# Attention rows in a tile of their own, and five steps that change places in a hand-written order

## The chip, the cores and the metric

The kernel runs on the 8 cores of one Trainium2 chip. Each core has TensorE (PE in the profile), VectorE (DVE), ScalarE (ACT), GpSimd (POOL) and SyncE (SP, which issues all loads here), each with an instruction queue of its own, worked off in order; they meet through semaphores. The metric is the device time of one launch in microseconds, that of the slowest core. The cores don't exchange data, and each makes 64 of the 512 output rows.

## The reference, cut to what matters

One decoder layer (DEPTH is 1), sequence 512, width 1024, float32:

```python
h = rmsnorm(x, norm_mix_g[l])
z = h @ w_in[l] + b_in[l]
y_a = fox_attention(fq, fk, fv, ff) @ w_br_a[l]          # 8 heads, 64 wide, causal with forget bias
y_b = (cb * causal_dwconv(cc * cx, sc_conv_w[l])) @ w_br_b[l]
y_c = nsa_attention(nq, nkc, nvc, nks, nvs, nkw, nvw, ng, ...) @ w_br_c[l]
mix = sigmoid(ga) * y_a + sigmoid(gb) * y_b + sigmoid(gc) * y_c
x = x + mix @ w_o[l]
u, v = split(rmsnorm(x, norm_ffn_g[l]) @ w_up[l]); u = causal_dwconv(u, ffn_conv_w[l])
x = x + (silu(u) * v) @ w_down[l]; return rmsnorm(x, norm_final_g)

# nsa_attention: three branches over the same queries, mixed by gates
k_cmp, v_cmp = gelu(blk_k @ w1_k) @ w2_k, gelu(blk_v @ w1_v) @ w2_v   # 31 blocks of 32 keys
pc = masked_softmax(q @ k_cmp * scale - slopes * dist_c); o_c = pc @ v_cmp
# o_s: selected blocks (all 8 of 8 here), o_w: sliding window of 512
out = g0 * o_c + g1 * o_s + g2 * o_w
```

## The kernel before, in words

**Weights in units.** The weights come as about 80 units of 1 MB (128 x 2048 floats), each read by one load into a raw slot. For float32 accuracy from faster products a unit is split in two: ScalarE rounds it (`hi`, tiles `w_hi` and `hi_x`), VectorE subtracts (`lo`, tiles `w_lo`, `lo_x`, `lo_h`, `lo_more`), and TensorE makes three products of each part (`acc3`, L744 to L746). A load waits until the unit that had its slot is done (`unit_done`), a `hi` until the unit four places earlier in the list is done.

**The order.** `schedule()` writes one list of steps, `SCHED`, and each engine goes through that list and does its own part of every step. A unit `n` brings: its products (`unit`), the steps put `first`, the `hi` of unit n+4, the steps put `before`, one or more turns of the attention loop, the unit's evacuation (`evac`), the `lo` of unit n+3, and the steps put `after`. `put(where, unit, steps)` hangs a step on one of the three places. So a step that is hung elsewhere moves in the queues of all engines at once, and what is behind it in a queue waits with it.

**The attention loop.** 24 passes: passes 0 to 7 are the FoX heads, then for each NSA head one of the selected and one of the window branch (8 is `sel`, 9 is `win`). A turn does the transposes of pass i-2 (`tr`: TensorE L956 into a bank `turn`, VectorE copies it to `p_t`, L1525), the values of pass i-3 (`pv`, L1079, into bank `out0` or `out1`) and the scores of pass i (`sc`: TensorE L1057 and L1058, VectorE's masked maximum L1515, ScalarE's exponential L1248). Passes 0 to 8 write their values to `O[0]`; from pass 9 on the window branch writes to `O[1]`. `pv 8` waits on `o_free[0]`, `pv 9` on `o_free[1]`.

**Banks.** The two `turn` banks are handed out alternately in the order of the steps that use them (`T_ORD`): every `tr`, the turns `fo`, `nq`, `cp`, `cb`, the two compression products (`hk`, `hv`) and `cmp_tr`. So a moved step changes which bank its neighbours get, and whose copy they wait for.

**The steps around the change** (units 11 to 22 are nq 0, nq 1, cb 0, cb 1, cc 0, cc 1, cx 0, cx 1, gb0 0, gb0 1, gb1 0, gb1 1):
- `blocks`, `cmp_in`: VectorE lays keys and values out by blocks (`cz`), TensorE multiplies them by w1 (L1088, 16 products of 66 columns each for keys and values), ScalarE and VectorE add the halves and ScalarE makes the gelu; `cmp_out` is the product with w2.
- `cmp_sc`: TensorE's scores against the compressed keys (L1107), VectorE scales and masks, takes the maximum (L1604), subtracts (L1606), ScalarE makes the exponential (L1259), VectorE sums (L1609). `cmp_tr` is the transposes of these rows, `cmp_pv` (L1114) their values in `O[1]`, `out cmp` their scaling into `o_tok` (L1546 to L1550), which frees `o_free[1]`.
- `out fox` scales the FoX values into `o_tok` (L1535 to L1537) and frees `o_free[0]`; `turn fo` transposes these rows. `out nsa` adds the other two branches to `o_tok`, by way of `o_tmp`.
- `turn cp` transposes the convolution's input `cc_tok`, ScalarE copies it to `conv_in`, and GpSimd makes the three-tap convolution (L718 to L728: a product for the first tap, for the two others a product `conv_tap` and an add). `turn cb` transposes its gate, and VectorE multiplies (L1644) once GpSimd is done, waits for ScalarE's rounding and subtracts.

Of the kernel before, what the change touches and what calls it, by code (L numbers as in the profile page):

```python
# [21 lines left out]
P = 128  # L22
# [5 lines left out]
ROWS = OWN + HALO  # L28
# [125 lines left out]
def schedule():  # L154

    first, before, after = {}, {}, {}
# [6 lines left out]
    def put(where, u, *steps):  # L163
        n = u if isinstance(u, int) else UNIT_NO[u]
        where.setdefault(n, []).extend(steps)
# [3 lines left out]
    put(before, ("fv", 1), ("turn", "fq"))  # L169
    put(before, ("kt", 5), ("turn", "vs"), ("turn", "vw"))  # L170
    put(before, ("win", "nq", 0), ("blocks",))
    put(before, ("win", "nq", 1), ("cmp_in",))
    put(first, ("win", "cb", 0), ("turn", "nq"))
    put(first, ("win", "cb", 1), ("cmp_out",))
    put(before, ("win", "cc", 0), ("cmp_sc",))
    put(first, ("win", "cc", 1), ("cmp_tr",))
    put(first, ("win", "cx", 0), ("turn", "fo"), ("cmp_pv",), ("out", "cmp"))
    put(before, ("win", "gb0", 1), ("turn", "cp"))
    put(before, ("win", "gb1", 0), ("turn", "cb"))
    put(first, ("br", 1, 1), ("turn", "no"))  # L180
    put(first, ("br", 0, 1), ("turn", "m0"))
    put(first, ("wo", 0, 0), ("turn", "m1"))
# [29 lines left out]
    i, lows, highs = 0, HI_SLOTS, HI_SLOTS  # L212
# [107 lines left out]
A_ORD, S_ORD, T_ORD = bank_orders()  # L320


def build_program(nc):
# [24 lines left out]
    with ExitStack() as ctx:  # L348
# [392 lines left out]
        def _(pe):  # L741
# [207 lines left out]
            def turn(key, ready, src, n=4):  # L949

                b, which, uses = t_bank(key)
                pe.wait_ge(*ready)
                pe.wait_ge(early_loaded, 16 * 7)
                take(t_free, which, uses)
                for i in range(n):
                    op = pe.transpose(b[:, ROWS * i:ROWS * i + ROWS], src(i), ident[0:ROWS, 0:ROWS])  # L956
                op.then_inc(t_done, 1)
# [4 lines left out]
            for step in SCHED:  # L962
# [22 lines left out]
                elif kind == "turn":  # L985
                    w = step[1]
                    if w == "rs":

                        b, which, uses = t_bank(step)
                        pe.wait_ge(rs_done, 1)  # L990
                        pe.wait_ge(early_loaded, 16 * 7)
                        take(t_free, which, uses)
                        for t in range(QT):
                            op = pe.matmul(b[:, P * t:P * t + P], rstd_col[:, t:t + 1].to_broadcast([P, P]), ident[:, :], start=True, stop=True)
                        op.then_inc(t_done, 1)
                        pe.matmul(t_bank("ss")[0][:, WIN_AT:WIN_AT + ROWS], rstd_col[:, QT:QT + 1].to_broadcast([P, P]), ident[:, P - ROWS:P],
                                  start=True, stop=True).then_inc(win_wide, 1)
                    elif w in ("vs", "vw"):
                        n = ("vs", "vw").index(w)
                        b, which, uses = t_bank(step)  # L1000
                        pe.wait_ge(kv_done, KV_NO[w] - KV_NO["vs"] + 1)
                        pe.wait_ge(early_loaded, 16 * 7)
                        take(t_free, which, uses)
                        for t in range(QT):
                            op = pe.transpose(b[:, P * t:P * t + P], kv_t[:, n, P * t:P * t + P], ident[:, :])
                        op.then_inc(t_done, 1)
                    elif w in ("fq", "nq"):
                        turn(step, (q_done, 1 + (w == "nq")), lambda i: q_tok[:, P * i:P * i + P])
                    elif w == "cp":
                        turn(step, (cp_done, 1), lambda i: cc_tok[:, P * i:P * i + P])  # L1010
                    elif w == "cb":
                        turn(step, (cb_done, 1), lambda i: cb_tok[:, P * i:P * i + P])
                    elif w in ("fo", "no"):
                        n = ("fo", "no").index(w)
                        turn(step, (o_done, n + 1), lambda i: o_tok[:, P * i:P * i + P])
                    elif w[0] == "m":
                        turn(step, (mix_done, int(w[1]) + 1), lambda i: mix[:, int(w[1]), P * i:P * i + P])
                    elif w[0] == "h":
                        if w == "h1":
                            turn_x2(1)  # L1020
                    elif w == "n2":

                        b, which, uses = t_bank(step)
                        pe.wait_ge(x2_root, 4)
                        pe.wait_ge(own2_done, 2)
                        take(t_free, which, uses)
                        pe.matmul(b[:, 0:1], own2[:, :], st2[:, 3:4], start=True, stop=True).then_inc(t_done, 1)
                    elif w[0] == "u":
                        c = int(w[1])
                        turn(step, (uv_done, 2 * c + 1), lambda i: u_tok[:, c % 2, P * i:P * i + P], UP_W[c] // P)  # L1030
                    else:
                        c = int(w[1])
                        b, which, uses = t_bank(step)
                        pe.wait_ge(uv_done, 2 * c + 2)
                        take(t_free, which, uses)
                        pe.wait_ge(ident2_done, 1)
                        for i in range(UP_W[c] // P):
                            op = pe.matmul(b[:, OWN * i:OWN * i + OWN], v_tok[:, c % 2, P * i:P * i + P], ident2, start=True, stop=True)
                        op.then_inc(t_done, 1)
# [306 lines left out]
        def _(dve):  # L1346
# [22 lines left out]
            def by_head(t):  # L1369
                return t.rearrange("p (h d) -> p h d", d=HEAD_DIM)  # L1370

            def per_head(t):
                return t.rearrange("p (h o) -> p h o", o=1).to_broadcast([ROWS, HEADS, HEAD_DIM])
# [53 lines left out]
            for step in SCHED:  # L1427
# [100 lines left out]
                elif kind == "out":  # L1528
# [4 lines left out]
                    if step[1] == "fox":  # L1533
                        dve.wait_ge(pv_done, HEADS)
                        done(dve.reciprocal(inv[:, 0, :], sums[:, 0:HEADS]))  # L1535
                        own(dve)
                        dve.tensor_tensor(by_head(o_tok[:, :]), by_head(O[0][0:ROWS, :]), per_head(inv[:, 0, :]), ALU.mult).then_inc(o_free[0], 1)  # L1537
                        dve.wait_ge(o_free[0], 1)
                        dve.sem_inc(o_done, 1)
                    elif step[1] == "cmp":  # L1540

                        dve.wait_ge(c_pv, 1)
                        dve.wait_ge(gate_ready, 1)

                        dve.wait_ge(t_done, T_ORD["turn", "fo"] + 1)
                        done(dve.reciprocal(inv[:, 1, :], c_st[:, 1, :]))  # L1546
                        own(dve)
                        done(dve.scalar_tensor_tensor(inv[:, 1, :], inv[:, 1, :], rowc[:, 1:2], gates[:, 0, :], ALU.mult, ALU.mult))
                        own(dve)
                        dve.tensor_tensor(by_head(o_tok[:, :]), by_head(O[1][0:ROWS, :]), per_head(inv[:, 1, :]), ALU.mult).then_inc(o_free[1], 1)  # L1550
                        dve.wait_ge(o_free[1], 1)
                    else:
                        dve.wait_ge(pv_done, len(PASSES))
                        for n in range(2):
                            own_sums = sums[:, HEADS:].rearrange("p (h b) -> p b h", b=2)[:, n, :]
                            done(dve.reciprocal(inv[:, 2 + n, :], own_sums))
                            own(dve)
                            done(dve.tensor_tensor(inv[:, 2 + n, :], inv[:, 2 + n, :], gates[:, 1 + n, :], ALU.mult))
                            own(dve)
                            done(dve.tensor_tensor(by_head(o_tmp[:, :]), by_head(O[n][0:ROWS, :]), per_head(inv[:, 2 + n, :]), ALU.mult))  # L1560
                            own(dve)
                            op = dve.tensor_tensor(o_tok[:, :], o_tok[:, :], o_tmp[:, :], ALU.add)
                            if n:
                                op.then_inc(o_done, 1)
                            else:
                                done(op)
                                own(dve)
# [29 lines left out]
                elif kind == "cmp_sc":  # L1597
# [7 lines left out]
                    dve.wait_ge(c_soft, 1)  # L1605
                    dve.tensor_tensor(c_p[:, :, :], c_p[:, :, :], c_st[:, 0, :].rearrange("p (h o) -> p h o", o=1).to_broadcast([ROWS, HEADS, NB]),  # L1606
                                      ALU.subtract).then_inc(c_soft, 2)
                    dve.wait_ge(c_exp, 1)
                    done(dve.tensor_reduce(c_st[:, 1, :], c_p[:, :, :], AX.X, ALU.add))  # L1609
                elif kind == "turn":  # L1610
                    w = step[1]
                    b, which, uses = t_bank(step)
# [243 lines left out]
```

## Time and profile before

| | us |
|---|---|
| median of three runs | 342.63 (342.38 to 343.14) |
| the profiled execution | 341.98 |
| its span, slowest core (5) | 340.2 |
| spans of the eight cores | 337.6 to 340.2 |

| engine | busy us of the span | share |
|---|---|---|
| TensorE | 320.3 | 94% |
| VectorE | 249.0 | 73% |
| ScalarE | 208.9 | 61% |
| GpSimd | 17.6 | 5% |
| 16 DMA engines | | 71% |

The span goes from the first instruction of a core to its last; the device time has 1.8 us more around it. Busy shares are means over stages with different limits: the stage of this change is 115 to 180 us, where the attention loop runs between the units of the input projection. All rows below are of core 5 unless their line says otherwise.

### The profile page before, as it was taken

Reading aid. Unit: us, or ns where it says so; the run is one execution under the profiler, and the core shown is the slowest. Engines: PE = TensorE matmul, PEld = TensorE weight load, DVE = VectorE, ACT = ScalarE, POOL = GpSimd, SP = SyncE. Lnnn points to the kernel's source line nnn. Section 1 sums busy time; section 2 is a strip of 40 time slices with the busy share of each in tenths; the row PEclk is TensorE's granted clock in tenths of the full one; section 3 lists DMA queues with packets and bytes.
Section 4 is the critical chain, followed back from the end, with each engine's and each line's share of the span. In section 5 each row is a group of like instructions: output and inputs, shape, how many; then the busy total and the mean of one; then the engine's idle time right before and its main releaser. Section 6 shows DMA issues by size and latency. Waiting matters only on the chain.

```text
span 340.2 us, 4473 instructions; the slowest of 8 cores (337.6 to 340.2 us)
## 1 busy us (share of the span) xinstructions
PE 320.3 (94%) x1645; PEld 217.7 (64%) x1645; DVE 249.0 (73%) x351; ACT 208.9 (61%) x263; POOL 17.6 (5%) x22
## 2 busy tenths in 40 slices
PE   8999999999999989889889999887999999999991
PEld 8888866887887756556556666444555445555760
DVE  1585789579545956889688887999569757575983
ACT  4683859666424476656656766556359766476674
POOL 1006000000000000000600000000220000000000
PEclk9999999999999979999979999997999999999998
DMA  7999998033125998659985577806699999999501
GB/s 176 226 339 298 360 337 295 25 123 123 41 84 217 318 329 249 232 175 313 321 320 182 210 266 307 281 26 246 245 310 330 343 341 336 354 352 339 172 0 31
DMA packets 13168, 81.41 MB, mean 239 GB/s; under 512 B 1564, under 2 KB 2012, under 8 KB 4315
## 3 DMA queue, kind: packets, MB, share of 16 engines
q1 hardware_dynamic: 13147, 81.13, 71.2%
q8 instruction: 13, 0.21, 0.2%
q14 instruction: 8, 0.07, 0.1%
HBM read 80.86 MB, written 0.26 MB: 238 GB/s over the span
## 4 chain that ended last, share of the span: by engine, by line
PE 66%; DVE 20%; issue 7%; ACT 4%; POOL 2%; DVEq 0%; ACTq 0%; POOLq 0%
PE acc L744 7%; PE acc L746 7%; PE acc L745 7%; PE acc L916 6%; PE out L916 4%; DVE w_lo L1352 3%; DVE lo_h L1352 3%; PE out L782 3%; PE out L1079 2%; DVE p_f L1515 2%; PE turn L956 2%; PE score L935 2%; ACT w_hi L1120 2%; PE score L932 2%; PE acc L753 1%
## 5 line engine op out<-in xcount | busy, mean ns | idle before, releaser
L1352 DVE TENSOR_TENSOR w_lo<-raw,w_hi 128x2048 fp32r<-128x2048 f32 (+1 forms) x33 | 68.9, 2093 | 17.6 <-ACT w_hi L1120 16.5
L1120 ACT ACTIVATE w_hi<-raw 128x2048 fp32r<-128x2048 f32 (+1 forms) x33 | 57.7, 1756 | 20.9 <-PE acc L746 9.9
L1248 ACT ACTIVATE p_f<-p_f,top 68x512 f32<-68x512 f32 x24 | 17.4, 724 | 24.9 <-DVE top L1518 24.6
L744 PE MATMUL acc<-w_hi,hw_hi 128*68 128x512 f32 x68 | 27.5, 404 | 0.0
L745 PE MATMUL acc<-w_hi,hw_lo 128*68 128x512 f32 x68 | 27.4, 403 | 0.0
L746 PE MATMUL acc<-w_lo,hw_hi 128*68 128x512 f32 x56 | 22.7, 406 | 0.0
L1352 DVE TENSOR_TENSOR lo_more<-raw_more,w_hi 128x2048 fp32r<-128x2048 f32 x8 | 18.3, 2289 | 5.9 <-ACT w_hi L1120 5.4
L1352 DVE TENSOR_TENSOR w_lo<-raw,hi_x 128x2048 fp32r<-128x2048 f32 x7 | 16.0, 2285 | 1.8 <-ACT hi_x L1120 1.6
L1120 ACT ACTIVATE hi_x<-raw 128x2048 fp32r<-128x2048 f32 x7 | 13.4, 1910 | 6.2 <-PE acc L746 4.0
L935 PE MATMUL score<-w_hi,a_t 128*128 128x512 f32 x40 | 16.4, 409 | 0.0
L1120 ACT ACTIVATE w_hi<-raw_more 128x2048 fp32r<-128x2048 f32 x8 | 15.3, 1910 | 1.7 <-PE acc L746 1.7
L1515 DVE CUSTOM_DVE_ANT_0 p_f<-score,alibi 68x512 f32<-68x512 f32 x16 | 11.0, 687 | 5.0 <-DVE p_t L1525 3.4
L744 PE MATMUL acc<-h_hi,w_hi 128*128 128x512 f32 x36 | 14.1, 392 | 0.0
L746 PE MATMUL acc<-h_lo,w_hi 128*128 128x512 f32 x36 | 14.0, 390 | 0.0
L745 PE MATMUL acc<-h_hi,w_lo 128*128 128x512 f32 x36 | 14.0, 389 | 0.0
L1352 DVE TENSOR_TENSOR lo_h<-raw_h,w_hi 128x2048 fp32r<-128x2048 f32 x6 | 13.7, 2288 | 0.4
L1120 ACT ACTIVATE w_hi<-raw_h 128x2048 fp32r<-128x2048 f32 x6 | 11.5, 1915 | 3.9 <-PE acc L746 3.6
L956 PEld LDWEIGHTS turn<-ident_sb,p_f 68*128 68x128 f32 x96 | 9.1, 142 | 7.4 <-issue 4.5
L745 PEld LDWEIGHTS acc<-w_hi,hw_lo 128*68 128x68 f32 x68 | 9.7, 142 | 6.4 <-issue 0.4
L744 PEld LDWEIGHTS acc<-w_hi,hw_hi 128*68 128x68 f32 x68 | 9.6, 141 | 6.4 <-issue 0.6
L956 PE MATMUL turn<-ident_sb,p_f 68*128 68x68 f32 x96 | 10.0, 226 | 3.6 <-DVE conv L1644 1.4
L746 PEld LDWEIGHTS acc<-w_lo,hw_hi 128*68 128x68 f32 x56 | 8.2, 146 | 5.7 <-issue 1.0
(370 smaller groups left out, 789.9 us busy)
## 6 DMA issues: line engine op xcount, KB each, us to landing
raw<-units SPq DMA_DIRECT2D x38, 1024.0 KB, 10.8
raw_more<-units SPq DMA_DIRECT2D x15, 1024.0 KB, 11.6
raw_h<-units SPq DMA_DIRECT2D x8, 1024.0 KB, 13.0
raw_x<-units SPq DMA_DIRECT2D x6, 1024.0 KB, 12.5
raw<-units SPq DMA_DIRECT2D x6, 512.0 KB, 13.0
raw_last<-units SPq DMA_DIRECT2D x2, 1024.0 KB, 11.6
x_t<-xt SPq DMA_DIRECT2D x3, 580.0 KB, 13.6
w_sb<-w SPq DMA_DIRECT2D x2, 512.0 KB
```

Of the source, the lines that this page charges most:

```text
L744: pe.matmul(to, hi, whi, start=first, stop=False)
L745: pe.matmul(to, lo, whi, start=False, stop=False)
L746: return pe.matmul(to, hi, wlo, start=False, stop=last)
L782: pe.matmul(O[1][:, 0:P], ones[:, :], ones[:, :], start=True, stop=True)
L916: op = pe.matmul(b[0:ROWS, 0:wide], h2_f[:, kk, :], whole[:, k, :], start=kk == 0, stop=kk == KT - 1)
L932: return pe.matmul(b[0:OWN, :], a_t[:, j, 0:OWN], lo[:, k, cs], start=False, stop=False)
L935: return pe.matmul(b[:, :], a_t[:, j, :], hi[:, k, cs], start=first, stop=last)
L956: op = pe.transpose(b[:, ROWS * i:ROWS * i + ROWS], src(i), ident[0:ROWS, 0:ROWS])
L1120: return act.activation(dst, src, ACT.Copy, **kw)
L1248: act.activation(p, p, ACT.Exp, scale=slope(i), bias=top[:, i:i + 1], accum_out=sums[:, i:i + 1]).then_inc(exp_done, 1)
L1352: dve.tensor_tensor(lo_of(n)[:, part], raw_of(n)[:, part], hi_of(n)[:, part].bitcast(F), ALU.subtract).then_inc(w_lo_done, 1)
L1515: dve.tensor_tensor_reduce(p_f[:, i % P_SLOTS, :], b[0:ROWS, :], bias, SCALE, -3e38, ALU.add, ALU.max, top[:, i:i + 1]) \
```

## The change

FoX attention rows are written to `o_tmp` instead of `o_tok`, so `turn fo` reads `o_tmp`; the wait for that turn, which `out cmp` had because it writes `o_tok`, goes to `out nsa`, the next writer of `o_tmp`. VectorE's sum of the compressed softmax moves from `cmp_sc` to `cmp_tr`. And these steps are hung elsewhere:

| step | before | after |
|---|---|---|
| `cmp_in` | nq 1, ahead of its pass | nq 1, behind pass, evacuation and `lo 15` |
| `cmp_tr` | cc 1, right behind its products | cx 0, right behind its products |
| `turn fo` | cx 0, right behind its products | cx 1, right behind its products |
| `cmp_pv`, `out cmp` | cx 0, behind `turn fo` | cx 0, behind pass, evacuation and `lo 20` |
| `turn cp` | gb0 1, behind `hi 24` | gb0 0, behind `hi 23` |
| `turn cb` | gb1 0, behind `hi 25` | gb1 0, behind pass, evacuation and `lo 24` |

```diff
     put(before, ("win", "nq", 0), ("blocks",))
-    put(before, ("win", "nq", 1), ("cmp_in",))
+    put(after, ("win", "nq", 1), ("cmp_in",))
     put(first, ("win", "cb", 0), ("turn", "nq"))
     put(first, ("win", "cb", 1), ("cmp_out",))
     put(before, ("win", "cc", 0), ("cmp_sc",))
-    put(first, ("win", "cc", 1), ("cmp_tr",))
-    put(first, ("win", "cx", 0), ("turn", "fo"), ("cmp_pv",), ("out", "cmp"))
-    put(before, ("win", "gb0", 1), ("turn", "cp"))
-    put(before, ("win", "gb1", 0), ("turn", "cb"))
+    put(first, ("win", "cx", 0), ("cmp_tr",))
+    put(after, ("win", "cx", 0), ("cmp_pv",), ("out", "cmp"))
+    put(first, ("win", "cx", 1), ("turn", "fo"))
+    put(before, ("win", "gb0", 0), ("turn", "cp"))
+    put(after, ("win", "gb1", 0), ("turn", "cb"))
     put(first, ("br", 1, 1), ("turn", "no"))
...
-                        turn(step, (o_done, n + 1), lambda i: o_tok[:, P * i:P * i + P])
+                        turn(step, (o_done, n + 1), lambda i: (o_tmp, o_tok)[n][:, P * i:P * i + P])
...
-                        dve.tensor_tensor(by_head(o_tok[:, :]), by_head(O[0][0:ROWS, :]), per_head(inv[:, 0, :]), ALU.mult).then_inc(o_free[0], 1)
+                        dve.tensor_tensor(by_head(o_tmp[:, :]), by_head(O[0][0:ROWS, :]), per_head(inv[:, 0, :]), ALU.mult).then_inc(o_free[0], 1)
...
                         dve.wait_ge(gate_ready, 1)
-                        dve.wait_ge(t_done, T_ORD["turn", "fo"] + 1)
...
                         dve.wait_ge(pv_done, len(PASSES))
+                        dve.wait_ge(t_done, T_ORD["turn", "fo"] + 1)
...
+                elif kind == "cmp_tr":
                     dve.wait_ge(c_exp, 1)
                     done(dve.tensor_reduce(c_st[:, 1, :], c_p[:, :, :], AX.X, ALU.add))
+                    own(dve)
```

## Rows read from the trace of the kernel before

**Rows 1.** The page, part 1: busy time, share, instructions

```profile
PE 320.3 (94%) x1645; PEld 217.7 (64%) x1645; DVE 249.0 (73%) x351; ACT 208.9 (61%) x263; POOL 17.6 (5%) x22
```

**Rows 2.** View of the cores

```profile
core 2: 337.7 us, clock 0.991
...
core 5: 340.2 us, clock 0.980
```

**Rows 3.** Windows: core 2's first, core 5's three; busy by engine, clock, DMA

```profile
121.00:125.50 4.50, 3.92 (x26) 2.74 (x27) 3.23 (x9) 4.42 (x9) 0.00 (x0) 1.00 0.97 337
...
121.00:125.50 4.50, 4.50 (x22) 2.83 (x23) 2.90 (x7) 4.09 (x7) 0.00 (x0) 0.62 0.99 342
169.00:178.00 9.00, 6.75 (x39) 4.35 (x39) 6.95 (x12) 4.34 (x7) 1.06 (x2) 0.81 0.94 335
210.00:240.00 30.00, 25.39 (x110) 14.66 (x109) 27.62 (x26) 16.34 (x14) 0.00 (x0) 0.94 0.54 185
```

**Rows 4.** Waits of TensorE, 100 to 215 us: total, times, longest

```profile
PE turn L956 <- DVE conv L1644: 1.4, 1, 1.4
PE turn L956 <- DVEq L1539: 1.3, 1, 1.3
PE out L1079 <- DVEq L1527: 1.1, 2, 0.9
```

**Rows 5.** Timeline (start, duration, what) at the compression products, TensorE and VectorE

```profile
116.21 3.68 PE L1088 MATMUL turn<-cz,w_sb 128*128 128x66 f32 x32
...
120.95 0.44 PE L956 MATMUL turn<-ident_sb,p_f 68*128 68x68 f32 x4 [1.06 <-DVEq L1587]
...
117.59 2.28 DVE L1352 TENSOR_TENSOR w_lo<-raw,w_hi 128x2048 fp32r<-128x2048 f32 x1
```

**Rows 6.** Timeline of TensorE, 140 to 157 us

```profile
140.34 0.34 PE L956 MATMUL turn<-ident_sb,c_p 68*128 68x68 f32 x2 [0.54 <-ACT c_p L1259]
141.23 0.44 PE L956 MATMUL turn<-ident_sb,p_f 68*128 68x68 f32 x4 [0.55 <-DVE p_t L1525]
...
152.04 0.41 PE L956 MATMUL turn<-ident_sb,p_f 68*128 68x68 f32 x4
152.29 0.65 PE L1079 MATMUL out<-nsa_v,p_t 128*68 128x64 f32 x8
...
153.25 0.40 PE L764 MATMUL acc<-rows,sel_r 104*68 104x512 f32 x1
...
156.25 0.41 PE L956 MATMUL turn<-ident_sb,p_f 68*128 68x68 f32 x4
```

**Rows 7.** Timeline of VectorE, 140 to 151 us

```profile
140.32 0.42 DVE L1609 TENSOR_REDUCE c_st<-c_p 68x8 f32<-68x256 f32 x1 [0.48 <-ACT c_p L1259]
...
142.17 2.28 DVE L1352 TENSOR_TENSOR lo_h<-raw_h,w_hi 128x2048 fp32r<-128x2048 f32 x1
...
146.10 0.69 DVE L1537 TENSOR_TENSOR o_tok<-out,inv 68x512 f32<-68x512 f32 x1
...
149.83 0.20 DVE L1546 RECIPROCAL inv<-c_st 68x8 f32<-68x8 f32 x1 [0.25 <-DVE y_lo L1425]
...
150.32 0.69 DVE L1550 TENSOR_TENSOR o_tok<-out,inv 68x512 f32<-68x512 f32 x1
```

**Rows 8.** Timeline, 164 to 180 us: GpSimd, VectorE, TensorE

```profile
164.09 0.63 POOL L728 TENSOR_TENSOR conv<-conv_in,cols_sb 128x264 f32<-128x264 f32 x1
164.68 2.71 POOL L723 TENSOR_TENSOR conv_tap<-conv_in,cols_sb 128x264 f32<-128x264 f32 x1
...
168.31 0.63 POOL L723 TENSOR_TENSOR conv_tap<-conv_in,cols_sb 128x264 f32<-128x264 f32 x1
...
164.62 2.28 DVE L1352 TENSOR_TENSOR w_lo<-raw,w_hi 128x2048 fp32r<-128x2048 f32 x1
169.86 0.44 DVE L1644 TENSOR_TENSOR conv<-turn,conv 128x272 f32<-128x272 f32 x1 [2.97 <-POOL conv L725]
...
179.19 0.70 PE L1079 MATMUL out<-nsa_v,p_t 128*68 128x64 f32 x8 [0.25 <-DVEq L1527]
```

## The prediction

> **What bounds the kernel now.** I read the page first. TensorE counts as busy for 94% of the span [rows 1], so time can only come from its gaps, from its clock, or from work that is cut; this change cuts none. The cores view and the view of windows say what a late stretch is worth. Core 5 ends 2.5 us after core 2 (340.2 against 337.7) [rows 2]. Between 121 and 125.5 us core 5 was granted 0.62 of the clock where core 2 had all of it, and between 210 and 240 us 0.94 [rows 3]: 4.5 x 0.38 = 1.7 us and 30 x 0.06 = 1.8 us of clock lost. Almost all of that is still there at the end, so nothing behind this stretch gives slack back: what TensorE is late by at 180 us, the kernel is late by. Around 169 to 178 us core 5 was granted 0.81 (9 x 0.19 = 1.7 us lost) [rows 3]; that is TensorE at 1.2 instead of 2.4 GHz for part of the stretch, the low clock below.
>
> Then the waits of TensorE between 100 and 215 us [rows 4]: 1.4 us for the convolution's product, 1.3 us for the FoX rows (`o_tok`), 1.1 us in two waits for `p_t`; and 1.06 us for the bank that the compression products hold [rows 5]. Two more, 0.54 and 0.55 us, stand in brackets at the compressed softmax's transposes and the next pass's [rows 6]. Together 1.4 + 1.3 + 1.1 + 1.06 + 0.54 + 0.55, about 6 us, the last of it just ahead of the low clock at 173. The edits aim at all of them.
>
> **The change part by part** (times are those of core 5's trace). On TensorE the values and scores of a pass, the bias product and the twelve products of a unit take 156.25 - 152.29 = 3.96 us, of which the unit with its bias is 3.00 (156.25 - 153.25) and so a product 0.23; with the four transposes (0.25) a turn of the loop is 4.21, without the bias product 3.98, a pass alone 1.2 [rows 6]. On VectorE a `lo` split takes 2.2 us to the next instruction and a `p_t` copy with the softmax pass behind it 1.5: 140.32 to 142.17 is 1.85, of which the sum ahead of the copy is 0.34 [rows 7].
>
> *Compression products behind the pass.* Now they run 116.21 to 119.89, then TensorE waits 1.06 for their bank [rows 5]. After, `tr 5` goes first (to 116.46), `pv 4` waits 0.14 for VectorE's `p_t` copy, the pass ends at 117.8, the key product takes half of 3.68, to 119.65. The value product now has the bank that `tr 5` used, and that one's copy is behind `lo 14` on VectorE: it starts at 117.59, so the copy ends at 120.3 [rows 5]. The value product waits 0.7 and ends at 122.2; unit cb 0 follows. Waits: 0.84 in place of 1.06, so -0.2. ScalarE's exponential table returns after the gelu in a gap ahead of `sc 8`, and the `q` chain follows the transposes by 4 us as now, so neither costs.
>
> *Compressed softmax one unit later.* The 0.54 (wait for the exponential) and 0.55 (the next pass's transposes for VectorE's copy) go [rows 6]. VectorE no longer stops 0.48 us for the exponential and its 0.34 us sum moves down, so it is 0.8 us earlier from there [rows 7]; `pv 7` waits 0.35 for the copy. Unit cx 0 starts 1.1 us earlier, at 141.36, and ends at 144.4.
>
> *FoX rows in `o_tmp`, their transposes later.* The wait of 1.3 stays: `pv 8` has its own wait on `o_free[0]`, which the same VectorE instruction frees, now at about 146.1 instead of 146.8 [rows 7]. TensorE passes `tr 9`, stands from 144.9 to 146.15, does `pv 8` and the scores (147.1), the compressed values (0.9; to 148.0) and unit cx 1 to 150.75, 1.3 us ahead of now.
>
> *The compressed output behind `lo 20`: a new wait.* `pv 9`, the first window pass, overwrites the bank that `out cmp` reads and waits on `o_free[1]`. Now that is free at 151.0, before TensorE comes (152.29) [rows 6, 7]. After, VectorE has in a row: `lo 19` to 148.35, the moved sum to 148.85, `p_t` and the softmax of pass 11 to 150.37, `lo 20` to 152.57, then 1.2 us of `out cmp` (149.83 to 151.01 now [rows 7]) to 153.8. `pv 9` starts at 153.9, after 2.6 us of idle following `turn fo` and `tr 10`. That is 1.6 us later than now, and all of TensorE's queue is behind it. VectorE has no idle time in this stretch, so TensorE's head start is of no use.
>
> *The convolution's turns.* Now VectorE ends `lo 23` at 166.8 and stands 2.97 us until GpSimd's chain ends at 169.8 [rows 8]; `tr 13`'s copy and `tr 14`'s bank are queued behind it, which makes the waits of 1.4 and 0.9 us and, I think, the low clock. After, `turn cp` is one unit earlier, at 157.9, `conv_in` is copied behind `hi 23` at about 160.2, and GpSimd starts at 160.5. Free, its chain is 0.6 for the first product and 1.55 for each of two taps (168.31 to VectorE's 169.86), 3.7 us; but the first `conv_tap` took 2.71, ending 0.5 after a `lo` split did, and the product ahead of it ran at 0.63 beside a softmax pass [rows 8]. So I let each `lo` hold GpSimd: `lo 22` to 162.7, then a product and a tap's product, `lo 23` 164.4 to 166.6, what is left of the add, the last tap: end at about 168.6. VectorE needs the result only at `turn cb`, now behind `lo 24`, at 170.8. The wait is gone, with 2 us to spare; if no `lo` held GpSimd the end would be 164.2 and the sum the same. (The Trainium skill speaks against this overlap: "SBUF — State Buffer", section "SBUF: two separate sides", has a VectorE instruction with two SBUF inputs keep the port pair that it shares with GpSimd for as long as it runs. The 2.71 beside 0.63 agrees, and by that rule too the chain would be stretched and stay under its cover.) From `pv 9` at 153.9: 3.96 + 0.25 (`turn cp`) + 3.98 + 4.21 + 4.23 (with `turn cb`) + 4.21 + the pass and `tr 16`, and `pv 15` starts at 176.45, held 0.25 by its copy as now. Now it starts at 179.19 [rows 8]: -2.7. The low clock of now accounts for 1.7 of the 2.7.
>
> *The clock.* No row shows a wait of 2.6 us in one piece here. The nearest rows: 1.4 and 0.9 us with four transposes between were followed by the low clock on each of the eight cores (core 5's row stands for them), 1.06 behind the compression products on three (core 5 is one, core 2 is not), 1.3 at 146.9 on none [rows 3, 4, 5]. The new wait, with two sets of transposes ahead, is nearest to the first, so I take the low clock behind it, 1.6 us of it on the path (1.7 lost, 0.1 of it in the wait at `pv 15`): `pv 15` at 178.0, -1.2. Bounds: 0 and 1.7.
>
> Every load in this stretch waits on `unit_done`; those of units 19 to 22 are issued 1.7 to 3 us later, but what they bring (units 33 to 36) is used some 40 us on. Cost nothing; without that cover it shows as ScalarE waiting for a load ahead of a `hi` of these units.
>
> **The sum.** -0.2 - 1.2 = -1.4 on every core. The slowest core also loses 0.9 to 1.6 now through the low clock behind the compression products; those now have whole score products ahead and the bank wait split in two, and I count half of it as gone on the slowest core: -0.5. The profiled execution took 341.98, 1.8 outside its span of 340.2, and the median of the runs shown is 342.63, 0.65 above it. 341.98 - 1.9 = 340.1 in the profiled one's terms; by the median, 340.7.
>
> **The rivals.**
> (a) The new wait at `pv 9` comes, but without a low clock behind it: -0.2 - 2.7, and -0.5 for the slowest core: 339.2. For it: a wait of 1.3 us left the clock alone. Against: 169 to 178 us on all cores. The same time would come out with a wait under 1 us, if VectorE were faster at `lo 20` than the rows say.
> (b) The low clock behind the new wait stays twice as long (another 1.6), since TensorE then runs in VectorE's shadow: 342.63 - 1.4 + 1.6, about 342.7: no change. Against: each low stretch here cost one helping of 1.7 us.
> (c) The other side: GpSimd is held by every VectorE instruction, not by `lo` alone. Its 3.7 us then find no room before `turn cb`, VectorE stands there up to 3.7 us from 170.8, `p_t` of passes 14 and 15 come late, `pv 15` starts at about 180 and what is left of a second low clock adds 0.6: +0.7 - 0.2 + 0.6, about 343.7. It decides from a GpSimd end later than 173.6. Against: one of its operations ran through a softmax pass at 0.63 [rows 8].
>
> **How the numbers follow.** Forecast (340.7, own range 339.8 to 341.8): 0.50. (a) 0.21. (b) 0.18. (c) 0.11. A measurement of this kernel can tell about 0.2%, 0.7 us, from no change. Faster: the forecast and (a), 0.71. Same: (b), 0.18. Slower: (c), 0.11. The range goes down to 338.6 (below (a), with the low clock behind the compression products gone on all cores) and up to 342.9 (through (b)); it leaves out (c) and some of (a).
>
> **What would show it.** In the changed profile: no wait behind the compression products longer than 0.9; the 1.3 at line 956 for `o_tok` now at line 1079 (`pv 8`); a wait of 2.3 to 2.8 us at line 1079 (`pv 9`) for the compressed output, and a granted clock under 1 in the 4 us behind it; VectorE never idle between 141 and 154; no wait of VectorE for GpSimd, GpSimd's chain ending 1 to 3 us ahead of `turn cb`; full clock from 165 to 178. I would be wrong if `pv 9` doesn't wait (then faster than (a)), or if VectorE still stands at the convolution.

## The result, and the profile after

The changed kernel takes 339.67 us in the median of six runs (339.55 to 340.94); the kernel before took 342.50 beside it (342.09 to 343.14). The ratio is 0.9926 [0.9907, 0.9946]: 0.7% faster, some 2.5 us with 1.8 to 3.2 as its interval. The comparisons leave out runs in which a whole die was disturbed, so two experiments below have one time only. Line numbers are one higher than before (L1080 for L1079, L957 for L956, L1526 for L1525).

The view of the cores of the profiled execution, which took 340.67, for [rows 2]:

```profile
core 1: 334.5 us, clock 0.996
...
core 4: 338.9 us, clock 0.981
core 5: 334.6 us, clock 0.997
```

The cores now lie 4.4 us apart, and by and large the longer a core's span, the lower its mean clock. So the clock is read next. Windows of core 4 and then of core 1 (start and end, length, busy and count of PE, PEld, DVE, ACT, POOL, granted clock, DMA share, GB/s), for [rows 3]:

```profile
116.00:128.00 12.00, 11.43 (x77) 8.59 (x76) 8.33 (x18) 7.49 (x15) 0.00 (x0) 1.00 1.00 332
149.00:160.00 11.00, 8.55 (x44) 5.57 (x43) 8.07 (x12) 4.04 (x7) 0.00 (x0) 0.69 1.00 321
169.00:178.00 9.00, 9.00 (x64) 6.13 (x63) 7.58 (x12) 6.68 (x9) 0.87 (x2) 1.00 0.85 254
210.00:240.00 30.00, 25.39 (x110) 14.61 (x109) 26.44 (x24) 15.76 (x12) 0.00 (x0) 0.94 0.50 169
```

```profile
149.00:160.00 11.00, 8.55 (x61) 5.91 (x60) 9.90 (x17) 6.56 (x9) 0.82 (x2) 1.00 0.97 315
210.00:240.00 30.00, 25.40 (x116) 14.47 (x115) 26.97 (x25) 16.12 (x14) 1.77 (x1) 1.00 0.55 199
```

One helping of the low clock, a stretch at 1.2 GHz, costs about 1.7 us of clock: 11 x 0.16 = 1.8 where this window shows 0.84, 30 x 0.06 = 1.8 behind 210. What it costs in time depends on where it falls, as the experiments show: 1.5 to 1.6 us here, nothing at one other place. All eight cores of the changed kernel have the full clock at 116 to 128 and at 169 to 178. Behind the new wait (149 to 160), cores 0, 2, 3 and 6 show 0.84, core 4 shows 0.69, two helpings (11 x 0.31 = 3.4 us), and cores 1, 5 and 7 none. The busy sums in this window are equal (8.55) on cores 1 and 4, so the same idle time brought the low clock on one core and not on the other.

TensorE's waits on core 4, 100 to 215 us (in total, times, longest), for [rows 4]:

```profile
PE out L1080 <- DVE o_tok L1550: 2.5, 1, 2.5
PE out L1080 <- issue: 1.1, 1, 1.1
...
PE turn L1089 <- DVE p_t L1526: 0.6, 1, 0.6
PE out L1080 <- DVEq L1528: 0.4, 1, 0.4
```

The wait for the convolution is gone, and the one for the FoX rows now stands at `pv 8` (the 1.1, which the view puts down to issue). New is the one of 2.5 us. The timeline of core 4 on TensorE, for [rows 5, 6, 8]:

```profile
118.41 1.90 PE L1089 MATMUL turn<-cz,w_sb 128*128 128x66 f32 x16
120.87 1.97 PE L1089 MATMUL turn<-cz,w_sb 128*128 128x66 f32 x16 [0.56 <-DVE p_t L1526]
...
139.19 0.71 PE L1080 MATMUL out<-fox_v,p_t 128*68 128x64 f32 x8 [0.43 <-DVEq L1528]
143.20 0.28 PE L957 MATMUL turn<-ident_sb,c_p 68*128 68x68 f32 x2
...
144.88 0.68 PE L1080 MATMUL out<-nsa_v,p_t 128*68 128x64 f32 x8 [1.15 <-issue]
...
152.62 1.14 PE L1080 MATMUL out<-nsa_v,p_t 128*68 128x64 f32 x8 [2.45 <-DVE o_tok L1550]
...
177.90 0.71 PE L1080 MATMUL out<-nsa_v,p_t 128*68 128x64 f32 x8
```

These are the two compression products (the second with its wait for the bank), `pv 7`, the compressed softmax's transposes, `pv 8`, `pv 9` and `pv 15`. `pv 9` itself takes 1.14 where it takes 0.68 on core 1, so I read the clock as low from the wait's end on. VectorE around that wait, and at the convolution, same core, for [rows 7, 8]:

```profile
144.93 2.29 DVE L1353 TENSOR_TENSOR lo_h<-raw_h,w_hi 128x2048 fp32r<-128x2048 f32 x1
147.14 0.41 DVE L1611 TENSOR_REDUCE c_st<-c_p 68x8 f32<-68x256 f32 x1
...
149.11 2.28 DVE L1353 TENSOR_TENSOR lo_h<-raw_h,w_hi 128x2048 fp32r<-128x2048 f32 x1
...
151.79 0.69 DVE L1550 TENSOR_TENSOR o_tok<-out,inv 68x512 f32<-68x512 f32 x1
...
165.88 2.35 DVE L1353 TENSOR_TENSOR w_lo<-raw,w_hi 128x2048 fp32r<-128x2048 f32 x1
...
172.30 0.43 DVE L1647 TENSOR_TENSOR conv<-turn,conv 128x272 f32<-128x272 f32 x1
```

The compressed output is behind `lo 20`, as foretold, and the convolution's product has no wait in front of it where it had 2.97. GpSimd's chain on the same core:

```profile
162.08 2.57 POOL L729 TENSOR_TENSOR conv<-conv_in,cols_sb 128x264 f32<-128x264 f32 x1
164.61 0.62 POOL L724 TENSOR_TENSOR conv_tap<-conv_in,cols_sb 128x264 f32<-128x264 f32 x1
...
166.16 2.56 POOL L724 TENSOR_TENSOR conv_tap<-conv_in,cols_sb 128x264 f32<-128x264 f32 x1
168.79 0.76 POOL L726 TENSOR_TENSOR conv<-conv,conv_tap 128x264 f32<-128x264 f32 x1
```

It runs from 162.08 to 169.55, 7.5 us, and ends 2.75 us ahead of its reader. Two of its products took 2.56 and 2.57 beside a `lo` split and one 0.62 without. ("SBUF — State Buffer" of the Trainium skill, section "SBUF: two separate sides", says that a VectorE instruction with two SBUF inputs keeps the shared ports until it ends. The trace agrees.)

### The profile page after: what moved, and what is told of

It is laid out like the page before. It is cut to its first block, busy times and chain, and to the rows that moved or that the text cites. A ratio compares the mean times of both kernels' runs of the same rounds, so it can differ in the third digit from the quotient of the medians.

```text
span 338.9 us, 4475 instructions; the slowest of 8 cores (334.5 to 338.9 us)
## 1 busy us (share of the span) xinstructions
PE 320.1 (94%) x1645; PEld 217.9 (64%) x1645; DVE 249.0 (73%) x351; ACT 209.1 (62%) x263; POOL 19.2 (6%) x22
## 4 chain that ended last, share of the span: by engine, by line
PE 73%; DVE 15%; issue 5%; ACT 3%; DMA 2%; SPq 0%; DVEq 0%; ACTq 0%
PE acc L745 9%; PE acc L747 9%; PE acc L746 9%; PE acc L917 6%; PE out L917 4%; PE out L1080 3%; DVE lo_h L1353 3%; PE turn L957 2%; DMA x_t<-xt 2%; DVE w_lo L1353 2%; PE score L936 2%; PE score L933 2%; PE acc L754 1%; PE acc L755 1%; PE score L1058 1%
## 5 line engine op out<-in xcount | busy, mean ns | idle before, releaser
L747 PE MATMUL acc<-w_lo,hw_hi 128*68 128x512 f32 x56 | 22.0, 393 | 0.0
L1080 PE MATMUL out<-nsa_v,p_t 128*68 128x64 f32 x128 | 11.1, 232 | 3.6 <-DVE o_tok L1550 2.5
L1526 DVE COPY p_t<-turn 128x272 f32<-128x272 f32 x24 | 10.5, 438 | 3.2 <-PE turn L957 2.5
L1080 PEld LDWEIGHTS out<-nsa_v,p_t 128*68 128x68 f32 x128 | 9.7, 147 | 4.1 <-issue 3.8
```

Source lines behind the costliest of these rows:

```text
L747: return pe.matmul(to, hi, wlo, start=False, stop=last)
L1080: op = pe.matmul(o[0:ROWS, c], p_t[:, i % 2, j, :], v, start=j == 0, stop=j == QT - 1)
L1526: dve.tensor_copy(p_t[:, i % 2, :, :], turned(b)).then_inc(t_free[which], 1)
```

## The experiments

My theory after the result, which the runs correct in two places: three parts with a value each. The convolution's turns take away a wait and a low clock; the compression products take away a low clock that some cores had; the moves of the rows (attention rows, compressed softmax and output) give nothing and bring the new wait, which costs only what its low clock costs. The rival: the wait at `pv 9` costs its own 1.6 us of lateness as well. The experiments first take the change apart, then touch the new wait alone. "Cores" is the mean span of all cores over the same runs, with the count of spans: it follows the helpings of all cores, where the device time follows the core with most of them. For the kernel before it is 338.6 to 338.8 in each comparison, 338.8 over 24 runs. The last column is read from the profiled execution, on the cores without a low clock between 116 and 160 us: the time from `pv 3`, which lies ahead of all moved steps, to `pv 15`, which lies behind them. Counted so, the offset with which a core comes into the stretch (`pv 3` starts between 111 and 114 us) drops out, and the cores of one kernel agree within 0.1.

| kernel | us, median (runs) | kernel before beside it | ratio [95%] | cores | `pv 3` to `pv 15` |
|---|---|---|---|---|---|
| the kernel before | | | | 338.8 (192) | 65.4 |
| the change | 339.67 (6) | 342.50 (6) | 0.9926 [0.9907, 0.9946] | 336.6 (48) | 62.3 |
| convolution only | 339.15 (7) | 342.15 (11) | 0.9905 [0.9865, 0.9945] | 335.8 (56) | 62.8 |
| all but the convolution | 343.09 (1) | 342.15 | | 340.2 (8) | 65.5 |
| output ahead of `lo 20` | 338.25 (5) | 342.15 | 0.9865 [0.9819, 0.9911] | 334.9 (40) | 62.3 |
| wait filled | 338.32 (5) | 342.15 | 0.9863 [0.9810, 0.9916] | 335.2 (40) | 62.3 |
| products only | 341.29 (2) | 342.50 (2) | | 337.6 (16) | 65.2 |
| convolution and products | 337.82 (4) | 342.50 | 0.9863 [0.9827, 0.9898] | 335.2 (32) | 62.6 |
| the same, mix waits filled | 337.25 (6) | 342.50 | 0.9844 [0.9824, 0.9863] | 334.7 (48) | 62.6 |
| `turn cp` only | 339.31 (4) | 342.50 | 0.9913 [0.9881, 0.9945] | 336.6 (32) | 63.5 |
| `turn cb` only | 341.01 (5) | 342.51 (11) | 0.9958 [0.9942, 0.9974] | 337.6 (40) | 63.9 |
| rows only | 342.86 (1) | 342.51 | | 340.4 (8) | 65.7 |

**Convolution only.** The kernel before with

```diff
-    put(before, ("win", "gb0", 1), ("turn", "cp"))
-    put(before, ("win", "gb1", 0), ("turn", "cb"))
+    put(before, ("win", "gb0", 0), ("turn", "cp"))
+    put(after, ("win", "gb1", 0), ("turn", "cb"))
```

> Kernel before with one part of the change: turn cp one unit earlier, turn cb behind lo 24. My theory (the convolution's turns carry the gain, the new wait at pv 9 takes part of it back): pv 9 stays at its place of before, without a new wait; the waits of 1.4 and 0.9 us and the low clock at 173 us go; so 2.3 + 1.6 = 3.9 us less, about 338.6, which is about 1 us less than the whole change (339.7). The low clock behind the compression products stays on some cores, and no core's span should fall under 333.5. Rival (the moves around the compressed branch and the attention rows carry the gain): no less than 341.

Measured: 339.15, 3.0 less, as much as the whole change or a little more, but not the 3.9 that I expected, 2.3 for the waits and 1.6 for the low clock. `pv 15` is 2.6 earlier, counted from `pv 3`, and from `pv 15` to the end nothing changes; "products only" below shows why the 1.6 are not there. VectorE has no wait at the convolution's product, no core has a low clock between 149 and 210, and cores 0, 3, 4 and 5 keep the one behind the compression products (0.86 at 116 to 128). `pv 3` and `pv 15` on core 1, which has no low clock ahead of them, and then on the changed kernel's core 1, which has none either:

```profile
112.24 0.65 PE L1079 MATMUL out<-fox_v,p_t 128*68 128x64 f32 x8
...
175.10 0.70 PE L1079 MATMUL out<-nsa_v,p_t 128*68 128x64 f32 x8 [0.90 <-DVEq L1527]
```

```profile
112.69 0.65 PE L1080 MATMUL out<-fox_v,p_t 128*68 128x64 f32 x8
...
175.06 0.70 PE L1080 MATMUL out<-nsa_v,p_t 128*68 128x64 f32 x8
```

The one comes to `pv 15` by way of the waits of before ahead of `pv 9` and a new one of 0.90, the other by way of 2.44 us at `pv 9` and none here. They are 62.86 and 62.37 us long: the wait at `pv 9` costs this core nothing against the old waits, and the changed kernel's other parts even bring 0.5, of which 0.2 is the compression products (65.4 to 65.2 and 62.8 to 62.6 in the table). Both kernels end at 334.5 on this core only because "convolution only" came to `pv 3` 0.45 us earlier, ahead of every moved step.

**All but the convolution.** The changed kernel with

```diff
-    put(before, ("win", "gb0", 0), ("turn", "cp"))
-    put(after, ("win", "gb1", 0), ("turn", "cb"))
+    put(before, ("win", "gb0", 1), ("turn", "cp"))
+    put(before, ("win", "gb1", 0), ("turn", "cb"))
```

> The whole change, with only the two convolution turns back at their old places. My theory: the new wait of 2.45 us at pv 9 stays and makes everything behind it 1.6 us late, VectorE's wait for GpSimd and both TensorE waits behind it come back about 1 us later than before, so 342.5 - 0.2 + 0.8, about 343, with up to 1.6 more where a core gets a low clock at both places: 342.3 to 344.6. Rival (the compressed branch's moves carry the gain): 340 to 341.

Measured: 343.09 in its one time, as expected, cores 1.4 above those of before. The wait at `pv 9` is the same 2.45, and VectorE's wait for the convolution is longer than before, since VectorE comes earlier and GpSimd doesn't (core 5):

```profile
170.40 0.44 DVE L1647 TENSOR_TENSOR conv<-turn,conv 128x272 f32<-128x272 f32 x1 [3.56 <-POOL conv L726]
```

Its windows show a helping behind each of the two waits:

```profile
149.00:160.00 11.00, 8.55 (x51) 5.60 (x50) 8.96 (x14) 5.33 (x7) 0.00 (x0) 0.84 0.98 332
...
180.00:210.00 30.00, 30.00 (x193) 19.97 (x190) 24.57 (x36) 19.13 (x24) 0.00 (x0) 0.94 0.60 209
```

The first is on six of the eight cores, the second on all. The second now begins late enough to run on behind `pv 15`: from there to the end all eight cores take 160.9 us, where in the kernel before those with the full clock behind 210 take 159.4.

**Output ahead of `lo 20`.** The changed kernel, but the compressed values and their output stand behind the evacuation, ahead of the `lo` split:

```diff
-    put(after, ("win", "cx", 0), ("cmp_pv",), ("out", "cmp"))
...
+        if u == ("win", "cx", 0):
+            steps += [("cmp_pv",), ("out", "cmp")]
```

> The whole change, but cmp_pv and out cmp stand ahead of lo 20 instead of behind it (all else equal). My theory (the wait at pv 9 is VectorE's lo 20 ahead of out cmp): that wait falls from 2.45 to about 0.3 us, no core has a low clock at 152 to 160 us, VectorE then becomes the limit later, since it has some 2 us of idle between 152 and 172 us, so of 2.1 us about 1 to 1.5 stay, and the low clock's 1.6 on the slowest core: about 337.3, between 336 and 338.5. Rival (VectorE is the bound of the stretch, so the order of its work doesn't matter): the wait comes back at p_t, 339.2 to 339.9.

Measured: 338.25, cores 334.9. The waits on core 5:

```profile
150.68 0.68 PE L1081 MATMUL out<-nsa_v,p_t 128*68 128x64 f32 x8 [0.26 <-DVE o_tok L1551]
155.82 0.47 PE L958 MATMUL turn<-ident_sb,cc_tok 68*128 68x68 f32 x4 [0.99 <-DVEq L1396]
175.28 0.70 PE L1081 MATMUL out<-nsa_v,p_t 128*68 128x64 f32 x8 [0.86 <-DVEq L1529]
```

Counted from `pv 3` (113.00 here), `pv 9` is 2.2 us earlier than on the changed kernel's core 1 (152.57, `pv 3` at 112.69), and `pv 15` 0.1. I had expected 1 to 1.5 us of the head start to last; nothing of it does. VectorE's queue takes it back, in the 0.99 and the 0.86 above. All eight cores are at 1.00 between 149 and 160. So what this kernel gains on the change, it gains by the clock.

**Wait filled.** The changed kernel with nine products ahead of `pv 9` that write a score bank which the next scores overwrite:

```diff
+                        fb, fw, fu = s_bank(("sc", 11))
+                        pe.wait_ge(s_free[fw], fu + 1)
+                        for _ in range(9):
+                            pe.matmul(fb[0:ROWS, :], q_hi[:, 0, 0, :], nsa_k[:, 0, :], start=True, stop=True)
```

> The whole change, with nine products of 512 columns that nothing reads put on TensorE inside the wait at pv 9 (9 x 0.23 = 2.1 us of the 2.45 us; they write a score bank that is free and is written anew afterwards). Nothing else moves. My theory (the low clock at 152 to 160 us comes from TensorE's idle time in that wait): the wait that is left is about 0.3 us, pv 9 starts when it does now, and no core has a granted clock under 1 between 149 and 160 us; the slowest core loses 1.6 us less, 338.0, between 337.4 and 338.6. Rival (the low clock there comes at random or by something else): low on five or six cores of eight still, 339.6.

Measured: 338.32, cores 335.2. VectorE's order is that of the change and `pv 9` comes when it came (core 5), only TensorE doesn't stand idle:

```profile
151.86 0.70 PE L1084 MATMUL out<-nsa_v,p_t 128*68 128x64 f32 x8 [0.30 <-DVE o_tok L1554]
```

```profile
149.00:160.00 11.00, 10.70 (x70) 6.99 (x69) 9.90 (x16) 6.33 (x10) 1.54 (x3) 1.00 1.00 328
```

No core has a low clock in this window. The device time is 1.4 us under the changed kernel's, the mean of the cores 1.4 (335.2 against 336.6). The rival falls by the kernel ahead of this one: here `pv 9` is as late as in the change, there it is 2.1 earlier, and both are at `pv 15` 62.3 us after `pv 3` and within 0.1 of each other in device time. Once the convolution's turns have moved, the lateness of `pv 9` costs nothing by itself.

**Products only.** The kernel before with

```diff
-    put(before, ("win", "nq", 1), ("cmp_in",))
+    put(after, ("win", "nq", 1), ("cmp_in",))
```

> Kernel before with one part of the change: the compression products behind the pass. My theory (only the low clock behind them is at stake): waits of 0.14 and 0.6 us in place of 1.06, so 0.2 us less on every core, and no core has a granted clock under 1 between 116 and 128 us, which takes 1.0 us from the slowest core: 0.8 to 1.2 us less than before. The convolution's waits and the low clock at 173 us stay. Rival (the low clock there is chance): some of eight cores still have it, 0.2 us less, no difference that can be measured.

Measured: 341.29 in two times (340.89 and 341.70), 1.2 less, as expected; cores 1.0 less. No core has a low clock at 116 to 128 (core 0):

```profile
116.00:128.00 12.00, 11.44 (x78) 8.59 (x77) 8.67 (x19) 7.12 (x14) 0.00 (x0) 1.00 0.99 307
```

The waits at the convolution stay, but the low clock behind them is now on five of eight cores and not on all. This move was not to touch that stretch, and I have no reading of why it thins out there. But it lets one see what that low clock costs. Cores 0 and 1, the window, `pv 3` and `pv 15` of each:

```profile
169.00:178.00 9.00, 6.28 (x45) 4.16 (x45) 7.81 (x13) 5.21 (x8) 0.27 (x1) 1.00 0.97 359
113.12 0.65 PE L1079 MATMUL out<-fox_v,p_t 128*68 128x64 f32 x8
178.30 0.70 PE L1079 MATMUL out<-nsa_v,p_t 128*68 128x64 f32 x8 [1.29 <-DVEq L1527]
```

```profile
169.00:178.00 9.00, 7.79 (x48) 5.42 (x49) 7.62 (x13) 5.71 (x8) 0.00 (x0) 0.81 0.65 223
112.60 0.65 PE L1079 MATMUL out<-fox_v,p_t 128*68 128x64 f32 x8
177.79 0.70 PE L1079 MATMUL out<-nsa_v,p_t 128*68 128x64 f32 x8 [0.28 <-DVEq L1527]
```

Core 0 has the full clock and waits 1.29 us for VectorE's copy at `pv 15`; core 1 has the low clock and waits 0.28. From `pv 3` they take 65.18 and 65.19, and from `pv 15` to the end 159.4 both (spans 337.7 and 337.2). So the low clock runs in a wait that TensorE would have anyway, since VectorE is late from its 2.97 us for GpSimd, and it costs nothing. The kernel before has the same low clock on all cores with the same 0.25 to 0.28 at `pv 15`; it is 0.2 longer up to there, which is the products' share. So the convolution's turns gain by VectorE's wait and not by the clock. On cores 2 and 7, where the low clock begins later and runs on behind `pv 15`, it costs 1.5 (160.9).

**Rows only.** The kernel before with the moves of `cmp_tr`, `turn fo`, `cmp_pv` and `out cmp`, and with `o_tmp`:

```diff
-    put(first, ("win", "cc", 1), ("cmp_tr",))
-    put(first, ("win", "cx", 0), ("turn", "fo"), ("cmp_pv",), ("out", "cmp"))
+    put(first, ("win", "cx", 0), ("cmp_tr",))
+    put(after, ("win", "cx", 0), ("cmp_pv",), ("out", "cmp"))
+    put(first, ("win", "cx", 1), ("turn", "fo"))
```

> Kernel before with the other parts alone: attention rows in o_tmp, turn fo later, compressed softmax's transposes one unit later, compressed values and output behind lo 20; compression products and the convolution's turns as before. Theory: the wait of 2.45 us at pv 9 comes, with a low clock behind it on most cores; VectorE then waits for GpSimd 1 to 2 us at the convolution, since TensorE brings cp later: 0 to 1.5 us slower than before, median about 343.2. Rival (these moves gain their 0.54 + 0.55 us of waits): 1 us less than before.

Measured: 342.86 in its one time, 0.35 more than before; cores 1.6 above those of before. Two views say why, those of "all but the convolution" again: the 2.46 at `pv 9` with 0.84 behind it on four cores, and VectorE's 3.56 at the convolution with a second low clock behind 166 on seven of the eight, again with 160.9 from `pv 15` to the end. `pv 15` itself comes 0.3 later than without these moves, here and in "all but the convolution" (65.7 against 65.4, 65.5 against 65.2). So with the convolution's turns in their old places the moves of the rows cost in two ways: a little lateness, and a low clock that is put where it is no longer covered.

**Convolution and products.** The change without the moves of the rows (both edits above, `o_tok` as before).

> Kernel before with two parts of the change, the compression products and the convolution's turns; attention rows, compressed softmax, values and output stay as before. Theory as it stands after e1, e3 and e4 (the other moves shift a wait inside a stretch that VectorE bounds, and cost only by the low clock behind pv 9): undisturbed cores end as in the whole change (about 334.5), no core has a low clock before 210 us, and the slowest core is 1.6 us better than in the whole change: 4.2 to 4.8 us less than before, the same as e3 and e4. Rival (the whole change's other moves bring something too): 1 us or more slower than e3 and e4.

Measured: 337.82, 4.7 less than before; cores 335.2, 3.4 less than beside it. Up to `pv 15` the two parts' own gains add up: 2.6 and 0.2, 65.4 to 62.6. The rows' moves bring another 0.3 there (62.3 in the change), and yet the change is slower, by 1.9 in device time and 1.4 in the mean of the cores. It has the low clock at `pv 9` on five cores, and behind 210 on four cores where this kernel has it on one; that the rows' moves cause the latter is not shown. The one helping left here is on core 6, behind 210:

```profile
210.00:245.00 35.00, 30.64 (x128) 17.25 (x129) 28.64 (x26) 17.54 (x18) 3.02 (x2) 0.95 0.57 198
```

It follows two waits of the mix's transposes for VectorE (core 6, 205 to 245 us), which the kernel before and the changed one have with the same 3.1 us:

```profile
PE turn L956 <- DVE mix L1407: 3.1, 2, 1.7
```

**The same, mix waits filled.** Five and seven products ahead of the two transposes:

```diff
+                        fb, fw, fu = t_bank(step)
+                        take(t_free, fw, fu)
+                        for _ in range((5, 7)[int(w[1])]):
+                            pe.matmul(fb[0:ROWS, :], sel[:, 0:ROWS], rows2[:, :], start=True, stop=True)
```

> As the one with convolution's turns and compression products only, and TensorE makes 5 and 7 products that nothing reads inside its waits of 1.4 and 1.7 us ahead of the transposes of mix (at 223 and 231 us), into the bank that these transposes then take. Theory (every low clock left comes from TensorE's idle time in those two waits, and it costs 1.6 us on the slowest core): no core has a granted clock under 1 between 210 and 240 us, and the slowest core ends at 334.5 to 335.2: 5.8 to 6.4 us less than before, the fastest of all kernels here. Rival (the low clock there comes from something else, such as the stretch's few products): clock 0.94 on some cores still, 4.5 us less than before.

Measured: 337.25, the fastest of all, 5.3 under the kernel before; less than the 5.8 to 6.4 that I expected. The same two views of core 6:

```profile
PE turn L956 <- DVE mix L1411: 0.2, 1, 0.2
```

```profile
210.00:245.00 35.00, 33.19 (x144) 18.55 (x144) 30.22 (x28) 17.73 (x18) 4.32 (x2) 1.00 0.63 221
```

All cores have the full clock there. The mean of the cores gains 0.5 by it and the device time 0.6, which with four and six runs is no more than their scatter; the spans of the profiled execution lie between 333.7 and 335.7.

**`turn cp` only, and `turn cb` only.** The two halves of the convolution's edit:

```diff
-    put(before, ("win", "gb0", 1), ("turn", "cp"))
+    put(before, ("win", "gb0", 0), ("turn", "cp"))
```

> Kernel before with turn cp alone one unit earlier; turn cb stays ahead of the pass of gb1 0. Theory (it is GpSimd's late start that VectorE waits for): GpSimd's chain starts about 5 us earlier and ends at 164 to 167, VectorE comes to turn cb at about 167 and waits under 0.5 us instead of 2.97; the low clock at 173 is gone: within 0.5 us of e1, 2.5 to 3.5 us less than before. Rival (it is turn cb's place ahead of the passes that matters, or lo splits stretch the chain past it): a wait of 1.5 us or more stays and less than half of the gain.

Measured: 339.31, 3.2 less as expected, cores 2.0 less. GpSimd starts a unit earlier and is done when VectorE comes; one `lo` split beside it took 2.77 (core 5) where the others take 2.28.

```diff
-    put(before, ("win", "gb1", 0), ("turn", "cb"))
+    put(after, ("win", "gb1", 0), ("turn", "cb"))
```

> Kernel before with turn cb alone behind lo 24; turn cp stays in gb0 1, so GpSimd starts at 164 us as before. Theory (GpSimd's late start, stretched by the lo splits, is what VectorE waits for): lo 24 now runs against the chain and holds it once more; GpSimd ends at about 172 instead of 169.8, VectorE comes to turn cb at 170.5 and waits about 1.4 us instead of 2.97; TensorE's waits of 1.4 and 0.9 us shrink to under 1 us together: 1.5 to 2.5 us less than before, less than turn cp alone gave (ratio 0.991). Rival (what matters is only that passes stand ahead of turn cb): as good as both turns together, 3 us or more.

Measured: 341.01, 1.5 less as expected, cores 1.2 less. GpSimd starts as late as before, and now meets two `lo` splits (core 2, GpSimd and VectorE):

```profile
164.80 2.71 POOL L723 TENSOR_TENSOR conv_tap<-conv_in,cols_sb 128x264 f32<-128x264 f32 x1
...
168.43 2.79 POOL L723 TENSOR_TENSOR conv_tap<-conv_in,cols_sb 128x264 f32<-128x264 f32 x1
...
172.16 0.44 DVE L1644 TENSOR_TENSOR conv<-turn,conv 128x272 f32<-128x272 f32 x1 [1.43 <-POOL conv L725]
```

So the earlier `turn cp` is the larger half, and the two overlap: `pv 15` comes 1.9 and 1.5 us earlier by the one and the other, and 2.6 by both.

## Why the prediction was right or wrong

The forecast, 340.7, was 1.0 above the median of 339.67, inside the whole range and on its side. But 339.67 lies just under the forecast's own range (339.8 to 341.8) and is nearer to the 339.2 of rival (a). By its steps:

- *The convolution's wait goes, with 2 us to spare.* Right: 2.75 to spare, a chain of 7.5 us against 8.1, held by `lo` splits as assumed. Rival (c), GpSimd held by every VectorE instruction, falls: one of its products ran at 0.62 to 0.63 in each chain, those beside a split at 2.56 to 2.80. From `pv 9` to `pv 15` I had 176.45 - 153.9 = 22.55 us; core 1 shows 175.06 - 152.57 = 22.49.
- *"The low clock of now accounts for 1.7 of the 2.7."* Wrong. In "products only" the same low clock costs nothing on the cores that have it there, and the move of the turns gains 2.6 up to `pv 15` by VectorE's wait of 2.97 alone. The forecast did not suffer by it, since its 2.7 came from start times and not from these shares; my expectation for "convolution only", which added them up, missed by 0.9.
- *A wait of 2.6 us at `pv 9`.* Right: 2.44 and 2.45. It came at 152.6 and not at 153.9, as I had worked on core 5's times, which carry the low clock behind the products; counted from `pv 3` it is 1.4 later than on a core of before that has none (39.9 against 38.5). "All of TensorE's queue is behind it" holds, since TensorE has no gap from there to `pv 15`. Yet that is no cost that could be saved: with `pv 9` earlier, VectorE's queue brings `pv 15` to within 0.1 of the same place. Filled or moved away, the wait changes nothing but the clock.
- *The waits ahead of it.* `pv 7` 0.43 (I had 0.35), `pv 8` 1.15 (1.25), the value product 0.56 (0.7). All in their place; the -0.2 of the products is there too (65.4 to 65.2).
- *The low clock behind the new wait, on all cores, 1.6 on the path.* Half right. It costs 1.5 there (`pv 15` 63.9 after `pv 3` with one helping, 62.3 with none). But it came on five of the eight, once twice as long, which is rival (b) on a single core, and not at all on three, which is rival (a). The spans tell: the three cores of before with no other low clock ahead of 280 us than the one at 169 to 178 ended at 337.6 to 337.7; cores 1 and 5, with none, end at 334.5 and 334.6 now, -3.1, where (a) has -2.9. Cores 0 and 6, with one helping at `pv 9` and none later, are at 336.4 and 335.1, -1.9 on average, where the forecast has -1.4.
- *The low clock behind the compression products half gone on the slowest core, -0.5.* This is the term that was mis-sized. It is gone on all cores in every trace that has the products behind the pass, 0.9 to 1.6 us instead of half of that. That is about half of the 1.0 by which the forecast was high. The other half I put down to the new low clock coming on five cores and not eight, so that fewer cores have it together with the one behind 210; no run settles that share.
- *Rival (b)'s sum.* 342.63 - 1.4 + 1.6 is 342.8 and not 342.7, and it leaves out the -0.5 that the forecast and (a) have.

## What to carry to other kernels

When TensorE is nearly always busy, price a wait twice: once as lateness, which brings nothing back where another engine's queue would hold the end of the stretch at the same place anyway, and once as a risk of the low clock, which costs 1.5 to 1.6 us a helping here and is paid by the slowest core. The low clock wants pricing by its place too: where TensorE would wait for another engine at the end of it, it cost nothing. A wait that can't be removed can be filled with products that nobody reads; that gave 1.4 us at one place, and at another it kept the full clock with a gain within the noise. Runs of two kernels are compared from a mark ahead of the change, not from the start. And a change made of parts that lie in different stages is to be taken apart: here two parts gave 4.7 us of device time and the third took 1.9 of it back.

## What the runs showed of the hardware that I had not expected

- The same idle time brings the low clock on some cores and not on others: at `pv 9` 2.44 or 2.45 us of wait left core 1 at 1.00 and core 4 at 0.69, with equal busy sums of 8.55. Which cores had it changed from run to run: core 1, free of it in the profiled execution (334.5, clock 0.996), was the slowest of the next (339.2, clock 0.981).
- A low clock can be free: in "products only" cores 1 and 4, with 0.81 at 169 to 178 us, and cores 0, 5 and 6, with 1.00, all took 65.2 us from `pv 3` to `pv 15`, and 159.4 from there to the end.
- A core's mean granted clock counts its helpings. Over the six runs of the changed kernel it takes four values, here with the helpings ahead of 280 us (behind that, every core of the profiled execution shows 0.95 to 0.97); the counts are read from the windows of that one execution: 0.996 or 0.997 at spans of 334.3 to 334.6 (none), 0.989 to 0.991 at 334.6 to 336.4 (one), 0.984 to 0.986 at 337.1 to 337.9 (two), 0.981 at 338.9 and 339.2 (three).
- Two engines that share a stretch hold each other both ways: a GpSimd product of 0.63 took 2.56 to 2.80 beside a `lo` split, and a `lo` split of 2.28 took 2.77 where GpSimd was first.
